# Key words of the full attention kept as even and odd halves, and read by turns

**Profiler page.** How to read it: one execution, slowest core, us unless ns; L and a number is a source line. 1 busy time by engine, 2 the same in 40 slices (tenths; PEclk the granted TensorE clock), 3 DMA queues, 4 the chain that set the end, 5 groups by cost and what they waited for, 6 DMA issues and landing times. The chain is left out here.

```text
span 3140.9 us, 45316 instructions
## 1 busy us (share of the span) xinstructions
PE 3055.5 (97%) x15912; PEld 2554.7 (81%) x15912; DVE 1470.6 (47%) x2604; ACT 1375.2 (44%) x2111; POOL 1343.7 (43%) x685
## 2 busy tenths in 40 slices
PE   8999999999999999999999999999999999999999
PEld 7788888788887788888788886777888867778887
DVE  5754336555525743346555424953222149532221
ACT  7865554322227866563322224564222245642222
POOL 3233333444453233334444453544444445444444
PEclk9999999999999999999999999999999999999999
DMA  3122222355522122222365523212323322122332
GB/s 146 60 84 91 90 84 86 105 210 199 195 94 90 61 83 87 90 90 94 114 212 193 189 84 114 75 34 81 100 100 107 106 105 74 36 80 101 101 106 93
DMA packets 93595, 333.28 MB, mean 106 GB/s; under 512 B 10864, under 2 KB 12080, under 8 KB 93232
## 3 DMA queue, kind: packets, MB, share of 16 engines
q1 hardware_dynamic: 91760, 325.52, 29.9%
q10 hardware_dynamic: 1728, 6.36, 0.5%
HBM read 329.69 MB, written 8.44 MB: 108 GB/s over the span
## 5 line engine op out<-in xcount | busy, mean ns | idle before, releaser
L440 POOL TENSOR_TENSOR wLo<-wring,wHi 128x1024 fp32r<-128x1024 f32 x482 | 1151.6, 2389 | 1604.3 <-ACT wHi L418 1604.1
L464 PE MATMUL psG<-hHi,wHi 128*128 128x512 f32 x2992 | 1156.4, 386 | 10.9 <-ACT whole L1929 3.7
L464 PE MATMUL psG<-hLo,wHi 128*128 128x512 f32 x2992 | 1144.2, 382 | 20.1 <-POOL hLo L505 16.7
L464 PE MATMUL psG<-hHi,wLo 128*128 128x512 f32 x2992 | 1138.5, 381 | 0.0
L418 ACT ACTIVATE wHi<-wring 128x1024 fp32r<-128x1024 f32 x482 | 508.3, 1055 | 894.9 <-PE psG L464 879.1
L464 PEld LDWEIGHTS psG<-hLo,wHi 128*128 128x128 f32 x2992 | 567.8, 190 | 120.4 <-POOL hLo L505 34.0
L464 PEld LDWEIGHTS psG<-hHi,wHi 128*128 128x128 f32 x2992 | 568.5, 190 | 115.4 <-issue 33.7
L464 PEld LDWEIGHTS psG<-hHi,wLo 128*128 128x128 f32 x2992 | 569.0, 190 | 76.3 <-issue 0.5
L464 PE MATMUL psG<-hidHi,wHi 128*128 128x512 f32 x704 | 267.9, 380 | 0.0
L464 PE MATMUL psG<-hidLo,wHi 128*128 128x512 f32 x704 | 267.0, 379 | 0.0
L464 PE MATMUL psG<-hidHi,wLo 128*128 128x512 f32 x704 | 267.0, 379 | 0.0
(11 more groups left out here) (332 smaller groups left out, 3423.2 us busy)
## 6 DMA issues: line engine op xcount, KB each, us to landing
wring<-in_w SPq DMA_DIRECT2D x490, 512.0 KB, 3.2
modw<-in_wmod SPq DMA_DIRECT2D x96, 512.0 KB, 5.4
e_copies<-e_rows ACTq DMA_DIRECT2D x8, 512.0 KB
T_tab<-e_copies SPq DMA_DIRECT2D x4, 1024.0 KB, 5.9
mask<-in_mask SPq DMA_DIRECT2D x2, 1536.0 KB, 6.0
xin_sb<-in_x SPq DMA_DIRECT2D x4, 512.0 KB, 4.7
e_copies<-e_rows ACTq DMA_DIRECT2D x8, 256.0 KB
out<-o_sb SPq DMA_DIRECT2D x4, 512.0 KB, 3.4
```

Of the source, the lines that this page charges most:

```text
L440: pool.tensor_tensor(wLo[:, c % CUTS, :, :], wring[:, c % RING, :, :], wHi[:, c % CUTS, :, :], ALU.subtract).then_inc(w_cut[c % CUTS], 1)
L464: mm = pe.matmul(psG[:, G.slot(u), :], w[:, c % CUTS, k, :], r(j), start=start and j == 0 and n == 0, stop=stop and j == len(kts) - 1 and ...
```

**Old kernel.**

| | before |
|---|---|
| time, median of 3 | 3144.92 us |
| profiled execution: its own time, span | 3142.74 us, 3140.9 us |
| PE busy | 3055.5 us (97%) |
| PE weight loads | 2554.7 us (81%) |
| VectorE busy | 1470.6 us (47%) |
| ScalarE busy | 1375.2 us (44%) |
| GpSimd busy | 1343.7 us (43%) |

**Task.**

```python
def differential_attention(q, k, v, lam_full, subln_g, lambda_init):
    ...
    qb = q.reshape(B, S // Q_BLOCK, Q_BLOCK, H, 2, Dh).transpose(1, 0, 2, 3, 4, 5)
    kk = k.reshape(B, S, H, 2, Dh)

    def block(qblk):
        s = jnp.einsum('bqhcd,bkhcd->bhcqk', qblk, kk, preferred_element_type=jnp.float32) * scale
        p = jax.nn.softmax(s, axis=-1)
        a = p[:, :, 0] - lam_full * p[:, :, 1]
        return jnp.einsum('bhqk,bkhe->bqhe', a.astype(v.dtype), v)
```

**Modification.** kHi and kLo keep the even keys in the first 256 words of a row and the odd ones in the last 256. The copies and subtractions read their source as pairs and write (and read kHi) with the two halves by turns. The score products read the halves by turns too, so the scores come out in the order of before. Number and sizes of the instructions stay.

```diff
                             for c in range(2):
                                 for k in (kHi, kLo):
-                                    mm = pe.matmul(psS[:, S.slot(n), c * 512:(c + 1) * 512], qBoth[:, c, n * P:(n + 1) * P], k[:, c, :],
+                                    mm = pe.matmul(psS[:, S.slot(n), c * 512:(c + 1) * 512], qBoth[:, c, n * P:(n + 1) * P], by_turns(k[:, c, :]),
                                                    start=k is kHi, stop=k is kLo)
...
                         for c, at in HALVES:
                             for o in (0, 64):
-                                ins = act.activation(kHi[o:o + 64, c, :], qk[at:at + 64, 1, :], ACT.Copy)
+                                ins = act.activation(by_turns(kHi[o:o + 64, c, :]), in_pairs(qk[at:at + 64, 1, :]), ACT.Copy)
                             ins.then_inc(qk_high, 1)
...
                         for c, at in HALVES:
                             until(dve, qk_high, (n - 1) * 3 + (2 + c))
                             for o in (0, 64):
-                                ins = dve.tensor_tensor(kLo[o:o + 64, c, :], qk[at:at + 64, 1, :], kHi[at:at + 64, c, :], ALU.subtract)
+                                ins = dve.tensor_tensor(by_turns(kLo[o:o + 64, c, :]), in_pairs(qk[at:at + 64, 1, :]), by_turns(kHi[at:at + 64, c, :]), ALU.subtract)
                         ins.then_inc(qk_cut, 1)
```

**Forecast.** TensorE was taken to bound the kernel, its score products waiting for the key words. Waits of 17.6 + 4.8 us less 1.5 us of faster reads gave 20.9 us slower, 3165.8 us, range 3158 to 3174 us.

**After the run.** New time over old: 1.0091, so slower.

The changed kernel takes 3172.53 us (median of 6 runs, 3171.21 to 3180.58) against 3144.99 us, a ratio of 1.0091 with a 95% interval of 1.0078 to 1.0104: 27.5 us slower.

What follows compares the result with a forecast made beforehand.

Steps and rivals of the forecast that it cites:

- The place of the wait: Score products at L846 start when VectorE writes the last low key word; six heads pay the longer chain fully, 17.6 us.
- The price of the passes: Strided key-word copies and subtractions rise from about 640 and 695 ns to 1162 and 1161 ns; last word 2.9 us later.
- The rival: SBUF-to-SBUF passes on 64 partitions keep 0.63 and 0.69 us; only the gain stays, 3143.4 us; 4% for within 0.2%.
- The first head of a layer: No wait before its score products today, but low words finish hardly before them; cost put at 2.4 us each, 4.8 together.
- The gain of the reads: Score products reading halves by turns take 381 instead of 393 ns; 128 save 12 ns each, 1.5 us on TensorE's path.
- The likeliest case: Waits before the score products grow to nearly 4 us with no clock fall counted; 20.9 us slower, 3165.8 us.
- the upper end of the range: A TensorE clock falling in the waits of nearly 4 us would add to the loss, up to 3174 us.
- the likeliest sum of 20.9 us: Whole-kernel loss: 17.6 us for six heads plus 4.8 for layers' first heads, less 1.5 for faster reads.

**Why the prediction came out as it did.**

The main cause: written by turns, the key words of the next head are ready 2.6 us later, and TensorE, which already waited for them in six of eight heads, stands idle for all of that (gaps ahead of the first score products 8.2 us before, 28.7 us after, eight heads together). At the end of the longer gaps, or up to 1.1 us behind it, its clock falls from 2.4 to 1.2 GHz, and the work behind a gap (8 score products and the projection of the gates, 7.0 us) then takes 8.5 to 8.7 us. With TensorE filled by small products in the same gaps, that work took 7.0 us everywhere and the kernel 3164.4 us instead of 3172.5, which is 18.4 us over the kernel before in place of 27.5. So of the 27.5 us that the change costs, about two thirds are waiting and one third is the clock. (In the traces the gaps are 20.5 us longer and the clock takes 11.2 us, less 1.8 us for faster reads; their sum is above 27.5, as the profiled execution of the changed kernel was itself slower than its median.)

- *The place of the wait.* The prediction said that the products of a head start when VectorE has written its last low word, and that a longer chain is paid in full. Right: in the six heads that waited already the gap grew by 2.6 us on average (7.7 to 23.4 us for six), and the chain by 2.58 us in the second head.
- *The price of the passes.* It took 1162 ns for a copy and 1161 ns for a subtraction from other tensors kept by turns. Right in kind, a bit high: they measure 1129 and 1077 ns. So a head pays 2.6 us and not 2.9, 15.6 us for six and not 17.6. The rival, that passes between SBUF tensors might keep their 0.63 and 0.69 us whatever the stride, did not come true. With the high words written in order and only the low words by turns, a subtraction took a median of 1058 ns, so nearly all of its price is the write. "SBUF — State Buffer" of the Trainium skill ("Door 1: The DMA port swizzle") says that SBUF is served in lines of 16 bytes and that each access that crosses to another line pays a penalty. For ScalarE and VectorE, whose words written by turns lie 1 KB apart, the trace agrees in direction (628 to 1129 ns, 686 to 1077 ns). No run varied the distance, so that it is the distance isn't shown.
- *The first head of a layer.* It was put at 2.4 us each. The gap grew by 2.4 us, and 0.3 us came back, as a wait for weights behind the scores (0.49 us before, none after) was swallowed (the score products and the gates' projection behind the gap took 7.4 us instead of 7.8, of which 0.1 are faster reads, in the layer where the clock stayed up).
- *The gain of the reads.* 12 ns for a product, 1.5 us in all. Measured with the reads alone changed: 14 ns (393 to 379), 1.8 us, and the kernel took 3141.7 against 3144.5 us, a difference too small to be told from noise. The 16-byte lines of "SBUF — State Buffer" of the Trainium skill would have made these reads slower; for TensorE's moving words the measurement goes the other way.
- *The step that failed: the clock was left out of the sum.* The likeliest case had the clock stay at full speed through waits of nearly 4 us, and its fall was only named as the upper end of the range. It fell in seven of eight heads, and the work behind a gap took 8.5 to 8.7 us instead of 7.0: 9.9 us in the six later heads and 1.3 us in one first head, 11.2 us. The profile before had an instance that could have been read ahead: it has a wait of 2.9 us ahead of 949 us. The 8 products of 128 columns behind that wait take 2.07 us, where the 8 ahead of it took 1.16:

```profile
935.92 1.16 PE L585 MATMUL psT<-rstd,spread 128*128 128x128 f32 x8 [0.19 <-DVE rstd L595]
...
949.21 2.07 PE L585 MATMUL psT<-rstd,spread 128*128 128x128 f32 x8 [2.90 <-PEq L814]
```

Windows there (us; busy time and count of PE, PEld, DVE, ACT, POOL; granted clock; DMA share; GB/s):

```profile
945.00:949.00 4.00, 1.28 (x22) 0.61 (x18) 0.95 (x1) 1.20 (x3) 0.00 (x0) 0.91 0.12 35
949.00:952.00 3.00, 2.79 (x13) 2.79 (x14) 0.68 (x2) 1.28 (x1) 0.00 (x0) 0.50 0.60 184
```

The kernel before also puts filling products (`keep_awake`) into waits of other stages. "TensorE: Matmul & The Clock Gate" of the Trainium skill ("HAM oscillation — how this bites in real kernels") describes the same sequence in a kernel that waits for transfers: a wait, the clock throttled again, the next block of work started cold, each time around. This trace agrees: the granted clock went to 0.50 in each of the six heads with a gap of 3.8 to 3.9 us. In three of these six it fell only 0.8 to 1.1 us after the work had begun again.

So the likeliest sum of 20.9 us was near in its waits (22.4 us forecast, 20.5 measured) and lacked 11 us of clock. The measured time lies inside the stated range, near its upper end, which had been put down to the clock; waits forecast 1.9 us too long hid a part of what the clock took.

**What to carry to other kernels.**

A layout that speeds up a reader must be paid by a writer: before 14 ns a product are taken on TensorE, see whether the writer's passes, here 0.4 to 0.5 us longer each, end the wait of that same reader. When a change lengthens a wait of TensorE from one to some 4 us, put a fall of the clock into the sum as a term of its own, here 1.5 to 1.7 us for each such wait, read from a stretch of fixed work. Small products that fill such a wait, and end before it does, bring that part back, once it is measured how long one of them takes.

**What the runs showed of the hardware that was not expected.**

- The clock's fall does not follow from the length of a gap alone. In the changed kernel, gaps of the same 2.66 us ahead of the first head of a layer left the clock at full speed in one layer (no product over 0.48 us) and not in the other (seven of over 0.6 us). With gaps of 2.7 to 2.8 us, in the kernel with only the subtractions by turns, two of six heads ran into half speed.
- The fall can come when TensorE is at work again. In four heads of the changed kernel it came 0.7 to 1.1 us behind the first score product, and the work behind the gap still took 8.7 us. In the sixth head:

```profile
1032.49 0.48 PE L846 MATMUL psS<-kHi,qBoth 128*128 128x512 f32 x1 [3.50 <-DVE kLo L1355]
...
1033.03 0.38 PE L846 MATMUL psS<-kHi,qBoth 128*128 128x512 f32 x1
...
1033.62 0.63 PE L846 MATMUL psS<-kHi,qBoth 128*128 128x512 f32 x1
```

- A product of 128 columns of plain fp32 leaves two records and takes 0.23 us at full clock (28 in 6.41 us), more than one of 512 columns of fp32r words (0.215 us from start to start).
- TensorE reads fp32r words by turns from two halves a little faster than words that lie in a row: 379 against 393 ns for one product, and 0.215 against 0.227 us from one start to the next.
- A VectorE subtraction of two SBUF tensors that starts while GpSimd is subtracting SBUF tensors lasts until 0.55 us behind the end of that (0.91 us where it writes by turns). This made single passes of 2.7 to 3.0 us, where the median is 0.7 or 1.1, in two of the edited kernels. Passes that had started before GpSimd began kept their time. So a chain of such passes that grows can run into GpSimd's work and pay far more than its own growth: the kernel with each subtraction made twice lost some 4 us to this in the first head of each layer.
